# A state-space scan: the direct term moved to VectorE and GpSimd, and the causal mask as a positive part under the exponential

**Profiler page.** One profiled execution on the slowest core, in us unless ns is written; L12 is line 12 of the kernel. 1 busy time (PEld: TensorE's weight loads), 2 busy tenths in 40 slices (PEclk: granted clock), 3 DMA queues, 4 the chain that ended last, 5 costly groups with the idle time before them and its releaser, 6 DMA issues.

```text
span 2523.3 us, 34462 instructions
## 1 busy us (share of the span) xinstructions
PE 2368.9 (94%) x12994; PEld 1990.8 (79%) x12994; DVE 1429.5 (57%) x1988; ACT 1064.6 (42%) x1545; POOL 455.3 (18%) x408
## 2 busy tenths in 40 slices
PE   9999998888899999879798999999999999999998
PEld 8788877767788788667588888888877778988887
DVE  5675677857477757668735423336656642542433
ACT  5553543435545334543344313325446652431331
POOL 0230232322333223135410000011002201000001
PEclk9999999899899999979899999999999999999999
DMA  5345552212235455343121222222211202222221
GB/s 199 136 181 178 182 178 95 94 61 88 89 122 189 160 176 188 136 161 139 70 100 68 100 100 97 87 79 99 103 52 36 70 34 101 84 100 99 86 98 67
DMA packets 56346, 282.49 MB, mean 112 GB/s; under 512 B 7996, under 2 KB 19008, under 8 KB 28336
## 3 DMA queue, kind: packets, MB, share of 16 engines
q1 hardware_dynamic: 34144, 213.84, 23.6%
q0 software_dynamic: 12560, 58.80, 6.7%
q10 hardware_dynamic: 9536, 8.39, 1.0%
HBM read 265.14 MB, written 15.86 MB: 111 GB/s over the span
## 4 chain that ended last, share of the span: by engine, by line
PE 76%; DVE 13%; ACT 5%; issue 3%; POOL 2%; DMA 0%; ACTq 0%; DVEq 0%; SPq 0%; POOLq 0%
PE ps L470 22%; PE ps L471 21%; PE ps L472 21%; DVE w_lo L1843 3%; ACT w_hi L1114 2%; PE ps L1017 1%; PE ps L1018 1%; PE ps L1019 1%; POOL gl L2863 1%; DVE tg L1908 1%; DVE v L2484 1%; PE ps L1051 1%; POOL sqsum L2791 1%; DVE ada_w L1851 1%; PE ps L790 1%
## 5 line engine op out<-in xcount | busy, mean ns | idle before, releaser
L470 PE MATMUL ps<-h_hi,w_hi 128*128 128x512 f32 (+1 forms) x2016 | 743.3, 369 | 35.0 <-DVE w_lo L1843 21.1
L471 PE MATMUL ps<-h_lo,w_hi 128*128 128x512 f32 (+1 forms) x2016 | 732.6, 363 | 0.0
L472 PE MATMUL ps<-h_hi,w_lo 128*128 128x512 f32 (+1 forms) x2016 | 732.0, 363 | 0.0
L1843 DVE TENSOR_TENSOR w_lo<-raw,w_hi 128x2048 fp32r<-128x2048 f32 x193 | 442.1, 2291 | 463.1 <-ACT w_hi L1114 462.9
L1114 ACT ACTIVATE w_hi<-raw 128x2048 fp32r<-128x2048 f32 x193 | 369.0, 1912 | 391.5 <-PE ps L472 389.2
L470 PEld LDWEIGHTS ps<-h_hi,w_hi 128*128 128x128 f32 x2016 | 387.7, 192 | 102.0 <-issue 19.7
L470 PE MATMUL ps<-a_hi,w_hi 128*128 128x512 f32 (+1 forms) x1164 | 428.6, 368 | 30.4 <-DVE f L2300 13.7
L471 PEld LDWEIGHTS ps<-h_lo,w_hi 128*128 128x128 f32 x2016 | 388.2, 193 | 57.7 <-issue 1.0
L472 PEld LDWEIGHTS ps<-h_hi,w_lo 128*128 128x128 f32 x2016 | 388.1, 192 | 57.5
L471 PE MATMUL ps<-a_lo,w_hi 128*128 128x512 f32 (+1 forms) x1164 | 424.9, 365 | 0.0
L472 PE MATMUL ps<-a_hi,w_lo 128*128 128x512 f32 (+1 forms) x1164 | 424.8, 365 | 0.0
(11 more groups left out here) (397 smaller groups left out, 2716.3 us busy)
## 6 DMA issues: line engine op xcount, KB each, us to landing
raw<-weights_dram SPq DMA_DIRECT2D x161, 1024.0 KB, 4.8
ada_w<-ada_dram POOLq DMA_DIRECT2D x48, 1024.0 KB, 5.1
raw<-weights_dram SPq DMA_DIRECT2D x32, 704.0 KB, 4.0
par<-par_dram SPq DMA_DIRECT2D x8, 1152.0 KB, 7.9
par_dram<-plane POOLq DMA_DIRECT2D x10, 512.0 KB, 3.9
tab<-tab_dram SPq DMA_DIRECT2D x8, 512.0 KB, 5.7
x_tok<-x_rows_dram SPq DMA_DIRECT2D x4, 512.0 KB, 5.8
x<-x_in_dram SPq DMA_DIRECT2D x1, 2048.0 KB, 14.2
```

What stands on the lines that cost most here:

```text
L470: nc.tensor.matmul(dst, w_hi[:, o:o + P], rhs_hi, start=start, stop=False)
L471: nc.tensor.matmul(dst, w_hi[:, o:o + P], rhs_lo, start=False, stop=False)
L472: return nc.tensor.matmul(dst, w_lo[:, o:o + P], rhs_hi, start=False, stop=last)
L1843: nc.vector.tensor_tensor(w_lo[:, o], raw[:, o], w_hi[:, o].bitcast(f32), SUB).then_inc(w_split, 1)
```

**Starting point.**

- median of 3 runs: 2524.06 us (2520.86 to 2525.45)
- the profiled execution: 2525.14 us, span 2523.3 us
- the scan's units in the span: about 1855 to 2061 us
- start of one unit's back matmuls to the next's, inside a group (1940.71 to 1953.97): 13.26 us
- the same across a group's end (1902.68 to 1915.04): 12.36 us
- busy over the whole span: PE 94%, PEld 79%, DVE 57%, ACT 42%, POOL 18%

**Reference program.**

```python
def _segsum(a):
    cs = jnp.cumsum(a, axis=-1)
    diff = cs[..., :, None] - cs[..., None, :]
    return jnp.where(jnp.tril(jnp.ones((t, t), dtype=bool)), diff, -jnp.inf)

    xdt = xs * dt[..., None]
    a_cs = jnp.cumsum(dt * a, axis=-1)          # falls along a chunk
    l_mat = jnp.exp(_segsum(a_dt))
    cb = jnp.einsum('bclgn,bcsgn->bcgls', c_in, b_in)
    y_diag = jnp.einsum('bcgls,bgrcls,bcsgrp->bclgrp', cb, l_mat, xdt)
    states = jnp.einsum('bclgn,bgrcl,bclgrp->bcgrpn', b_in, jnp.exp(a_cs[..., -1:] - a_cs), xdt)
    # carry over the chunks: carry = exp(a_cs[-1]) * carry + states
    y_off = jnp.einsum('bclgn,bcgrpn,bgrcl->bclgrp', c_in, prev, jnp.exp(a_cs))
    y = y_diag + y_off + xs * d                 # xs * d is the direct term
    y = y * silu(z)                             # then an RMS norm over each group
```

**Patch.**

- The direct term is no longer a matmul: VectorE multiplies x in token order by `m2_d` per head (`x_skip`), GpSimd adds it to the carried term (`carry`), and VectorE's sum ahead of the gate takes that. In the first unit of a group, which has no carried term, VectorE adds `x_skip` itself.
- The mask is no longer a matmul: ScalarE takes Relu of the negated difference and Exp of the negated result, so that no exponent is positive, and GpSimd multiplies the product of B and C by a triangle of ones (`mask_cb`).
- GpSimd takes over the state's weighted tokens (`state_weights`) and the low part of the normalised output (`y_low`) from VectorE.
- ScalarE's first decays of the next unit stand ahead of the square of this one.

The core of the diff (left out are the declarations of the tiles and of the row `m2_d`, now one value per head on all partitions):

```diff
@@ -971,19 +978,15 @@
 
             pe.wait_ge(sem(f"acs_row{a}"), 16 * (i + 1))
             if a:
-                pe.wait_ge(sem("exp_a"), i + 1)
+                pe.wait_ge(sem("below"), 2 * i + 1)
             else:
                 pe.wait_ge(sem(f"acs_col{i % 2}"), 16 * (i // 2 + 1))
-                if i == 0:
-                    pe.wait_ge(sem("m2_act"), M2_STEP["mask_done"])
                 if i in (0, 3 * NB):
                     pe.wait_ge(sem("const18"), 48 if i == 0 else 64)
                 if i:
-                    pe.wait_ge(sem("exp_b"), i)
-            nc.tensor.matmul(as3(bank(6), 4), ident_r[:, :], mask_r[:, :].rearrange("p (o t) -> p o t", o=1).broadcast_to([P, 4, P]),
-                             start=True, stop=False)
+                    pe.wait_ge(sem("below"), 2 * i)
             nc.tensor.matmul(bank(6), cols18[i % 2][0:18, :], rows18[near(i)][0:18, a * T:(a + 1) * T],
-                             start=False, stop=True).then_inc(sem(f"diff{a}"), 1)
+                             start=True, stop=True).then_inc(sem(f"diff{a}"), 1)
 
         def unit_front(i):
 
@@ -1039,17 +1042,14 @@
             if c:
                 pe.wait_ge(sem("prev_done"), 3 * grp + c)
                 nc.tensor.matmul(bank(1), xblk(20 + grp, c), prev[:, :], start=True, stop=True).then_inc(sem("off_psum"), 1)
-            pe.wait_ge(sem("skip_set"), grp + 1)
             pe.wait_ge(sem("xdt_done"), i + 1)
             pe.wait_ge(sem("m_a"), i + 1)
             for q_ in range(4):
                 if q_ == 2:
                     pe.wait_ge(sem("m_b"), i + 1)
-                nc.tensor.matmul(bank(0, P, off=q_ * P), xblk(4 * grp + q_, c), skip_diag[:, q_ * P:(q_ + 1) * P], start=True, stop=False)
-                for s in range(2):
-                    hh = 2 * q_ + s
+                for hh in (2 * q_, 2 * q_ + 1):
                     last = nc.tensor.matmul(bank(0, 64, off=hh * 64), lmat[near(i)][:, hh * P:(hh + 1) * P], xdt[:, hh * 64:(hh + 1) * 64],
-                                            start=False, stop=(s == 1))
+                                            start=True, stop=True)
             last.then_inc(sem("y_psum"), 1)
             if c < NB - 1:
                 pe.wait_ge(sem("xdtd_done"), 3 * grp + c + 1)
@@ -1724,9 +1724,6 @@
             if s == 0:
                 act.wait_ge(sem("m2_dve"), M2_STEP["acs_done"])
                 nc.scalar.activation(acs_part[0], acs_row, ACT.Copy).then_inc(sem("m2_act"), 1)
-                act.wait_ge(sem("causal_landed"), 16)
-                nc.scalar.activation(ident_r[:, :], ident[:, :], ACT.Copy)
-                nc.scalar.activation(mask_r[:, :], causal[:, :], ACT.Copy).then_inc(sem("m2_act"), 1)
             elif s == 2:
                 act.wait_ge(sem("m2_pe"), M2_STEP["rows_t"])
                 act.wait_ge(sem("m2_pe"), M2_STEP["alast_done"])
@@ -1755,7 +1752,10 @@
             act.wait_ge(sem(f"diff{a}"), i + 1)
             if i:
                 act.wait_ge(sem("y_psum"), i)
-            nc.scalar.activation(lmat[near(i)][:, a * T:(a + 1) * T], bank(6), ACT.Exp).then_inc(sem("exp_b" if a else "exp_a"), 1)
+            lm = lmat[near(i)][:, a * T:(a + 1) * T]
+            nc.scalar.activation(lm, bank(6), ACT.Relu, scale=-1.0).then_inc(sem("below"), 1)
+            act.wait_ge(sem("below"), 2 * i + a + 1)
+            nc.scalar.activation(lm, lm, ACT.Exp, scale=-1.0).then_inc(sem("exps"), 1)
 
         def gate_tanh(i):
 
@@ -1797,10 +1797,11 @@
         gate_tanh(0)
         for i in range(UNITS2):
             more, c = i + 1 < UNITS2, i % NB
+            if more:
+                decays(i + 1, 0)
             y_norm(i)
             if more:
                 bc_copy(i + 1)
-                decays(i + 1, 0)
             y_deviation(i)
             if more:
                 decays(i + 1, 1)
@@ -2659,25 +2660,25 @@
         tiles("m2_x", conv4, (xc, 2), (C["conv"], 2), (C["step"], 4), splits="inside", then=decay_parts)
         dve.wait_ge(sem("m2_act"), M2_STEP["cdec_done"])
 
+        def head_skip(i):
+            o = 8 * (i // NB)
+            return vs("m2_d", o, o + 8).rearrange("p (a o) -> p a o", o=1).broadcast_to([P, 8, 64])
+
         def token_x(i):
 
-            c = i % NB
             dve.wait_ge(sem("xt_psum"), i + 1)
             if i:
                 dve.wait_ge(sem("y_psum"), i)
+            nc.vector.tensor_tensor(as3(x_skip[:, :], 8), as3(bank(5), 8), head_skip(i), MUL)
             nc.vector.tensor_tensor(as3(xdt[:, :], 8), as3(bank(5), 8), per_head(dt_t, i), MUL).then_inc(sem("xdt_done"), 1)
-            if c < NB - 1:
-                dve.wait_ge(sem("xdt_done"), i + 1)
-                if states_before(i):
-                    dve.wait_ge(sem("st_psum"), states_before(i))
-                nc.vector.tensor_tensor(as3(xdtd[:, :], 8), as3(xdt[:, :], 8), per_head(decay, i), MUL).then_inc(sem("xdtd_done"), 1)
 
         def weights(i, a):
 
-            dve.wait_ge(sem("exp_b" if a else "exp_a"), i + 1)
-            dve.wait_ge(sem("bc_copied"), i + 1)
+            dve.wait_ge(sem("exps"), 2 * i + a + 1)
+            dve.wait_ge(sem("m2_pool"), cb_masked(i))
             l4 = as3(lmat[near(i)][:, a * T:(a + 1) * T], 4)
-            nc.vector.tensor_tensor(l4, l4, cbm.rearrange("p (o t) -> p o t", o=1).broadcast_to([P, 4, P]), MUL).then_inc(sem("m_b" if a else "m_a"), 1)
+            cb4 = cbm.rearrange("p (o t) -> p o t", o=1).broadcast_to([P, 4, P])
+            nc.vector.tensor_tensor(l4, l4, cb4, MUL).then_inc(sem("m_b" if a else "m_a"), 1)
 
         def gate_z(i):
 
@@ -2687,7 +2688,7 @@
         def y_carried(i):
 
             dve.wait_ge(sem("off_psum"), offs_before(i) + 1)
-            chain(nc.vector.tensor_tensor(as3(y_off[:, :], 8), as3(bank(1), 8), per_head(ea_t, i), MUL))
+            off_scaled[i] = mark(nc.vector.tensor_tensor(as3(y_off[:, :], 8), as3(bank(1), 8), per_head(ea_t, i), MUL))
 
         def y_gated(i):
 
@@ -2696,11 +2697,9 @@
             if i:
                 dve.wait_ge(sem("back_psum"), i)
             if i % NB:
-                chain(nc.vector.tensor_tensor(y_tok[:, :], bank(0), y_off[:, :], ADD))
-                src = y_tok[:, :]
-            else:
-                src = bank(0)
-            nc.vector.scalar_tensor_tensor(y_tok[:, :], src, 0.5, z_gate[:, :], MUL, MUL).then_inc(sem("gated"), 1)
+                dve.wait_ge(sem("m2_pool"), carried(i))
+            chain(nc.vector.tensor_tensor(y_tok[:, :], bank(0), (y_off if i % NB else x_skip)[:, :], ADD))
+            nc.vector.scalar_tensor_tensor(y_tok[:, :], y_tok[:, :], 0.5, z_gate[:, :], MUL, MUL).then_inc(sem("gated"), 1)
 
         def state(i):
 
@@ -2716,11 +2715,6 @@
             dve.wait_ge(sem("y_std"), i + 1)
             chain(nc.vector.reciprocal(y_std[:, :], y_std[:, :]))
             nc.vector.tensor_scalar(std_diag[:, :], ident[:, :], y_std[:, 0:1], None, MUL).then_inc(sem("ydiag_done"), 1)
-
-        def y_low(i):
-
-            dve.wait_ge(sem("y_hi"), i + 1)
-            nc.vector.tensor_tensor(y_block(a_lo, i), as3(y_scaled[:, :], 4), y_block(a_hi, i).bitcast(f32), SUB).then_inc(sem("y_lo"), 1)
 
         token_x(0)
         weights(0, 0)
@@ -2730,8 +2724,6 @@
             more, c = i + 1 < UNITS2, i % NB
             if c:
                 y_carried(i)
-            if i:
-                y_low(i - 1)
             y_gated(i)
             if c < NB - 1:
                 state(i)
@@ -2998,13 +2989,32 @@
             grp, c = divmod(i, NB)
             gp.dma_start(cols18[i % 2][2:18, :], acs_dram[16 * grp:16 * grp + 16, c * P:(c + 1) * P]).then_inc(sem(f"acs_col{i % 2}"), 16)
 
-        def skips(grp):
-            for q_ in range(4):
-                ins = gp.tensor_scalar(skip_diag[:, q_ * P:(q_ + 1) * P], ident[:, :], v("m2_d", 4 * grp + q_), None, MUL)
-            ins.then_inc(sem("skip_set"), 1)
+        def mask_cb(i):
+
+            gp.wait_ge(sem("bc_copied"), i + 1)
+            if i == 0:
+                gp.wait_ge(sem("causal_landed"), 16)
+            gp.tensor_tensor(cbm, cbm, causal[:, :], MUL).then_inc(sem("m2_pool"), 1)
+
+        def state_weights(i):
+
+            gp.wait_ge(sem("xdt_done"), i + 1)
+            if states_before(i):
+                gp.wait_ge(sem("st_psum"), states_before(i))
+            gp.tensor_tensor(as3(xdtd[:, :], 8), as3(xdt[:, :], 8), per_head(decay, i), MUL).then_inc(sem("xdtd_done"), 1)
+
+        def carry(i):
+
+            gp.wait_ge(dve_step, off_scaled[i])
+            gp.wait_ge(sem("xdt_done"), i + 1)
+            gp.tensor_tensor(y_off[:, :], y_off[:, :], x_skip[:, :], ADD).then_inc(sem("m2_pool"), 1)
+
+        def y_low(i):
+
+            gp.wait_ge(sem("y_hi"), i + 1)
+            gp.tensor_tensor(y_block(a_lo, i), as3(y_scaled[:, :], 4), y_block(a_hi, i).bitcast(f32), SUB).then_inc(sem("y_lo"), 1)
 
         head_rows(0)
-        skips(0)
         gp.wait_ge(sem("m2_dve"), M2_STEP["acs_split"])
         for grp in range(4):
             for k in range(2):
```

(41 more changed lines are left out.)

**Forecast.** The prediction took TensorE to bound the scan: 2524 us, less 28 us of removed matmuls, plus 7 us of new waits, gives 2503 us, range 2493 to 2515.

**Outcome.** New time over old: 0.9975, so close to no change.

The change takes 2518.72 us (median of 12, 2511.24 to 2524.49) where the kernel before takes 2524.8 us (median of 12): a ratio of 0.9975, interval 0.9967 to 0.9983, or about 6 us. It is faster, by less than a third of the 21 us that were forecast, and above the range that was given. The executions of the change lie further apart than those of before. The first trace, shown here, is of the longest one (2524.5 us); a second one is among the experiments.

What follows compares the result with a forecast made beforehand.

Steps and rivals of the forecast that it cites:

- 7 were counted: In the scan: 5 us back from TensorE's waits on the diagonal plus 2 us at the scan's end.
- TensorE bounds the scan, and both kinds of matmul lie on its path: In the scan: TensorE, busy 50.00 of 50 us, sets the end; direct-term and mask matmuls all lie on that path.
- What a unit saves, 1.76 us: TensorE, each unit: four direct-term matmuls 1.12 us and two mask matmuls 0.64 us removed; 28 us in 16 units.
- The work added elsewhere fits: Each unit: ScalarE's 9.6 us fits into 11.5 us, VectorE stays, GpSimd's added work of some 8 to 11 us fits.
- 5 us back at the groups' ends, for a wait on the diagonal: Units where both engines split weights: VectorE reaches the diagonal late, TensorE waits 1 to 2 us, three times.
- The sum on GpSimd ahead of the gate delays it: Ahead of the gate: the sum with the carried term, now on GpSimd, makes the gate 1 to 2 us later.
- About 2 us at the end of the scan: Scan's end: TensorE waits for the last gate and the last low part, now on GpSimd; about 2 us.
- The strongest way to the other side, GpSimd's operations with broadcast operands above 2.72 us: Loop carry through GpSimd: at 4 us an operation, about 14 us a unit, ending near 2536 us; slower had chance 0.06.

**Why the prediction was wrong.**

The direction was right and the size was not. Of 28 us that the matmuls were to save, 21 were to remain; about 6 did. The main cause is at the ends of the first three groups and at the end of the scan: the chain that splits the next weight tile became longer while TensorE became faster, so TensorE now waits 2.5 us for the split at each group's end and 5.0 us for the gate of the last unit (1.7 us before), and in most of these places runs at half clock for a while afterwards. Together, with the last low part behind the scan, these places cost 16 to 23 us in two traced executions, where 7 were counted; the other step that failed is the saving of a unit, 6.4 us too large over the scan. With the splits inside the scan cut to 128 of 2048 columns (the rest of those tiles keeps older values), the wait inside the scan vanished, the one at its end fell from 5.0 to 2.4 us, a group's end took 11.0 us in place of 13.6 to 16.0, and the kernel took 2506.9 us in place of 2518.7.

- **TensorE bounds the scan, and both kinds of matmul lie on its path: right.** Inside a group a unit fell from 13.26 to 11.91 us.
- **What a unit saves, 1.76 us: mis-sized; it measured 1.35 us, 21.6 us in 16 units in place of 28.** It was counted from the start of each removed matmul to the start of the next. The direct term alone saved 0.88 us (13.26 to 12.38) where four times 0.28 was counted, and the mask alone 0.42 us (13.26 to 12.84) where twice 0.32 was counted. The distance from a matmul's start to the next one's includes gaps that do not go with it. From the last z matmul ahead of the mask (1936.72) to the first one behind the differences (1937.69) there were 0.97 us before, and after the change there are 0.74 us (1920.05 to 1920.79): 0.23 us saved, not 0.32. The eight head matmuls with their direct terms took 2.62 us (1929.04 to 1931.66), and without them 1.73 us (1886.10 to 1887.83), since the heads' own matmuls, which lay 0.39 us a pair, now lie 0.43 apart.
- **The work added elsewhere fits: right as a sum, not as an order.** GpSimd's 128x512 operations took 1.17 to 1.27 us in the mean, below the 1.72 us reckoned with, and TensorE waits for them in no unit inside a group. ScalarE's two Relu passes a unit fit into its busy time as well (35.64 of 50 us). But the square root came later, the second Relu came ahead of the table load that Exp needs, and all of that ahead of the first weight split: that split began 0.13 us ahead of TensorE's back matmuls (those with the diagonal, for the normalisation) in place of 2.25, so 2.1 us later. With the mask as a matmul and ScalarE's order as before, and the direct term left changed, it began 1.78 us ahead, and there was no wait for the split at a group's end. Whether the Relu passes or the new order of ScalarE's decays did more stays open; no run has one without the other.
- **5 us back at the groups' ends, for a wait on the diagonal: the wrong wait, and too small.** No wait on the normalisation's diagonal shows. TensorE waits for the second split, which VectorE does behind the gate, which needs the first split done. The slack there had been 1.2 us before (split done at 1910.86, TensorE there at 1912.02); the split moved 2.3 us back (1.36 with the mask alone changed, 0.68 with the direct term alone) and TensorE 1.2 us ahead: 2.5 us of wait. Against the 11.0 us that each takes with the splits cut short, the groups' ends cost 16 us together in one traced execution of the change and 9.4 us in a second one.
- **The sum on GpSimd ahead of the gate delays it: right in kind, a part of the wait.** With that sum alone put back on VectorE, the wait fell from 2.5 to 1.5 us and the kernel took 2512.1 us. It isn't the cause by itself: with the sum on GpSimd and the old mask there was no such wait, and with the new mask and no such sum there was one of 0.63 us.
- **About 2 us at the end of the scan: too small.** The back matmuls of the last two units lay 14.53 us apart before and 19.07 us (18.88 in the second execution) after, where 13.2 would have been left by the saving alone: 5.7 to 5.9 us. The low part on GpSimd adds 1.1 us behind that (from there to the end 453.46 us in place of 452.39, and 452.38 with the mask alone changed and the low part on VectorE).
- **Not forecast: 4 us gained at the start.** TensorE's first wait in the scan, for bank 6, ends with Relu and no longer with an Exp behind its table load: 2.31 us in place of 3.49, with full clock behind it (granted 1.00 in place of 0.54 over the 6 us behind the wait). The start took 5.4 us less, of which 1.35 is the unit's own. To this the change owes most of its measured 6 us, and that is luck: without it about 2 us would have been left.
- **The strongest way to the other side, GpSimd's operations with broadcast operands above 2.72 us: it did not come.** The state weights with their broadcast operand took 1.17 us in the mean.

The sum from the traces, in us: -21.6 for 16 units, -4.1 at the start, +16.1 or +9.4 at the groups' ends, +5.9 or +5.7 at the scan's end, +1.1 behind it: -2.6 or -9.5 in the two executions of the change (the traces give -2.8 and -9.5 directly, from the start of the scan to the end), with -6.1 measured over twelve.

What the clock takes is a matter of the execution. Behind the six waits of 2.5 us in the two traced executions of the change, the matmuls ran at half the rate (granted clock 0.50, the lower of the two levels) in three, for a shorter time in one, and at full rate in two. With 128x512 matmuls of no use put into those waits, and TensorE so kept busy, three of three groups' ends kept the full clock, and the kernel took 2512.6 us in place of 2518.7 (medians) although it did more work. Three places are few; that the fall follows from the idling is supported, and not proven, by them. The Trainium skill's page "TensorE: Matmul & The Clock Gate", section "What's actually happening", says of slow matmuls at a kernel's start that their number varies from run to run. No run here looks at a kernel's start; behind these waits the traces show a like variation, 16.0 us and 13.6 us for the same group's end.

**What to carry to other kernels.**

When the bounding engine gets faster, every chain that had been just in time for it is a candidate for the new bound: before counting a gain, list what the engine waits on at the rare units too (here those with the weight splits), and read the slack of each in the trace; 1.2 us was easily read here, and it was less than the 1.35 us saved in one unit. Price a removed matmul by what the stretch between its neighbours becomes without it, not by the distance between starts. Extra passes on an engine that is busy 63% of the time (ScalarE in the scan before) can still cost, where they stand ahead of something late; look at the order, and at where table loads land.

**What the runs showed of the hardware.**

VectorE and GpSimd slowed each other. The triangle on GpSimd took 0.45 us in one unit and 1.40 us in another, where it started inside a 2.28 us split on VectorE and ended 0.32 us behind it; and VectorE's product of 0.69 us took 1.46 us when it started 0.13 us behind a 1.03 us operation of GpSimd. The timeline of the kernel after, two places:

```profile
1904.65 2.28 DVE L1844 TENSOR_TENSOR w_lo<-raw,w_hi 128x2048 fp32r<-128x2048 f32 x1
...
1905.85 1.40 POOL L2997 TENSOR_TENSOR bc_tok<-bc_tok,causal 128x128 f32<-128x128 f32 x1 [1.14 <-ACT bc_tok L1748]
```

```profile
1919.75 0.45 POOL L2997 TENSOR_TENSOR bc_tok<-bc_tok,causal 128x128 f32<-128x128 f32 x1 [1.40 <-ACT bc_tok L1748]
...
1920.18 1.03 POOL L3004 TENSOR_TENSOR xdtd<-xdt,tok 128x512 f32<-128x512 f32 x1
1920.31 1.46 DVE L2681 TENSOR_TENSOR lmat<-lmat,bc_tok 128x512 f32<-128x512 f32 x1 [1.13 <-POOL bc_tok L2997]
```

In both places the one that started later ended only after the other. The Trainium skill's page "SBUF — State Buffer", section "Who interferes with whom", says that a VectorE instruction with two inputs in SBUF contends with a GpSimd instruction that reads SBUF, and that the order of issue decides which of the two is blocked; the trace agrees (0.45 and 1.40 us, 0.69 and 1.46 us). This would account for a part of the 1.0 us by which the wait at a group's end fell when the sum of carried and direct term was put back on VectorE: VectorE's gate product took 0.69 us there in the first group's last unit, and 0.94 us in the change, where it started while GpSimd worked on the low part. No run took this apart.
